# Differential attention: exponentials written to the score banks, both maps normalised from there, lambda applied in the same instruction

**Trace summary.** One profiled execution on the slowest core, in us unless ns is written; L12 is line 12 of the kernel. 1 busy time (PEld: TensorE's weight loads), 2 busy tenths in 40 slices (PEclk: granted clock), 3 DMA queues, 4 the chain that ended last, 5 costly groups with the idle time before them and its releaser, 6 DMA issues. The chain is left out here.

```text
span 3907.1 us, 49897 instructions
## 1 busy us (share of the span) xinstructions
PE 3601.4 (92%) x19658; PEld 2934.7 (75%) x19658; DVE 1652.6 (42%) x2665; ACT 910.5 (23%) x2424; POOL 1902.8 (49%) x733
## 2 busy tenths in 40 slices
PE   8899997799998899999957999998999998889999
PEld 6787874677775788878756888776888877678887
DVE  5522326898366411144375211355311326641114
ACT  2333333223134111011251111134101123411101
POOL 5444440523532455555644555532565553245554
PEclk9999995888998999999978999999999999899999
DMA  4236881244221222222202222221222221122222
GB/s 135 92 110 102 109 119 55 68 111 106 104 76 55 90 100 97 97 86 89 86 2 81 87 97 97 87 98 60 87 97 97 97 95 69 55 92 97 97 97 76
DMA packets 96732, 346.76 MB, mean 89 GB/s; under 512 B 27414, under 2 KB 46230, under 8 KB 61720
## 3 DMA queue, kind: packets, MB, share of 16 engines
q1 hardware_dynamic: 84176, 318.31, 27.4%
q10 hardware_dynamic: 12360, 25.70, 1.9%
HBM read 320.90 MB, written 18.87 MB: 87 GB/s over the span
## 5 line engine op out<-in xcount | busy, mean ns | idle before, releaser
L311 POOL CAST wh<-raw 128x2048 fp32r<-128x2048 f32 x269 | 515.7, 1917 | 1623.1 <-PE bank L353 1310.5
L313 POOL TENSOR_TENSOR wl<-raw,wh 128x2048 fp32r<-128x2048 f32 x269 | 1247.1, 4636 | 21.5
L351 PE MATMUL bank<-XTh,wh 128*128 128x512 f32 (+1 forms) x2448 | 951.0, 388 | 32.4 <-DVE XTl L1200 15.1
L352 PE MATMUL bank<-XTh,wl 128*128 128x512 f32 (+1 forms) x2448 | 935.7, 382 | 0.0
L353 PE MATMUL bank<-XTl,wh 128*128 128x512 f32 (+1 forms) x2448 | 935.4, 382 | 0.0
L351 PEld LDWEIGHTS bank<-XTh,wh 128*128 128x128 f32 x2448 | 467.5, 191 | 143.1 <-issue 30.5
L353 PEld LDWEIGHTS bank<-XTl,wh 128*128 128x128 f32 x2448 | 466.4, 191 | 89.8
L352 PEld LDWEIGHTS bank<-XTh,wl 128*128 128x128 f32 x2448 | 467.7, 191 | 84.6
L352 PE MATMUL bank<-wh,HTl 128*128 128x512 f32 x1024 | 403.4, 394 | 0.0
L351 PE MATMUL bank<-wh,HTh 128*128 128x512 f32 x1024 | 401.7, 392 | 0.0
L353 PE MATMUL bank<-wl,HTh 128*128 128x512 f32 x1024 | 397.4, 388 | 0.0
(11 more groups left out here) (375 smaller groups left out, 4143.0 us busy)
## 6 DMA issues: line engine op xcount, KB each, us to landing
raw<-in_weights SPq DMA_DIRECT2D x270, 1024.0 KB, 4.8
B<-bias_d ACTq DMA_DIRECT2D x8, 1024.0 KB, 5.6
B<-bias_a ACTq DMA_DIRECT2D x8, 512.0 KB, 13.4
bias_d<-O SPq DMA_DIRECT2D x16, 256.0 KB, 21.9
MO<-HS SPq DMA_DIRECT2D x64, 64.0 KB, 2.6
bc<-in_ln_g ACTq DMA_DIRECT2D x8, 512.0 KB, 6.8
bc<-in_ln_b ACTq DMA_DIRECT2D x8, 512.0 KB, 7.7
X<-in_x SPq DMA_DIRECT2D x4, 512.0 KB, 7.9
```

The source lines that it names most:

```text
L311: pool.tensor_copy(wh[s][:, :], raw[r][:, :]).then_inc(w_high.h, 1)
L313: pool.tensor_tensor(wl[s][:, :], raw[r][:, :], wh[s][:, :].bitcast(F32), ALU.subtract).then_inc(w_split.h, 1)
L351: nc.tensor.matmul(psum, sh, mh, start=first, stop=False)
L352: nc.tensor.matmul(psum, sl, mh, start=False, stop=False)
```

**Old kernel.**

- median time of 3 runs: 3903.22 us
- profiled execution, its own time: 3908.86 us
- its span in the profile: 3907.1 us
- TensorE matmul busy: 3601.4 us (92%)
- VectorE / ScalarE / GpSimd busy: 1652.6 / 910.5 / 1902.8 us (42% / 23% / 49%)
- the attention of layer 0 / of layer 3: about 1072 to 1270 us / 3215 to 3428 us of the span
- GpSimd L313 in the attention of layer 3: 8 times, 4.49 to 4.61 us each
- waits of TensorE over 1 us at the transposes (L1423) for L1583, ahead of the last two heads' blocks: layer 0: 1.63, 1.57, 4.22, 1.57 us
- the same, layer 3: 1.57, 5.74, 1.57, 4.22, 1.87 us
- granted clock 1186 to 1190, 1190 to 1194, 1194 to 1198 us: 0.81, 0.50, 0.84
- granted clock 3266 to 3270, 3270 to 3274, 3274 to 3278 us: 0.65, 0.50, 0.57
- granted clock 3336 to 3340, 3340 to 3344 us: 0.86, 0.72
- VectorE L1582, 512 columns, between 1085 and 1260 us: mean 486 ns
- VectorE L1569, 512 columns, same stretch: mean 691 ns
- ScalarE L1488, 512 columns, same stretch: mean 715 ns

**Reference program.**

```python
lam_full = jnp.exp(jnp.sum(lam32[0] * lam32[1])) - jnp.exp(jnp.sum(lam32[2] * lam32[3])) + lam_init
for blk in range(S // BLOCK):                       # 4 blocks of 128 queries
    qs, ke = blk * BLOCK, blk * BLOCK + BLOCK
    s = jnp.einsum('bmqd,bmkd->bmqk', q[:, :, qs:ke], k[:, :, :ke])
    s = jnp.where(rel >= 0, s + bias, -jnp.inf)
    a = jax.nn.softmax(s, axis=-1).reshape(B, H, 2, BLOCK, ke)
    a = a[:, :, 0] - lam_full * a[:, :, 1]
    outs.append(jnp.einsum('bhqk,bhkv->bhqv', a, v[:, :, :ke]))
o = rms_norm_2(jnp.concatenate(outs, axis=2), subln) * (1.0 - lam_init)
```

**Patch.** The exponentials are written into the PSUM banks that held the scores, and no longer over the biased scores in `SC`. The second map is scaled from its bank into `SC` by one instruction that multiplies by the reciprocal of the sum and by lambda; the separate product of these two is gone. The first map is read from its bank. Since the banks now hold the exponentials, the scores of block n wait until block n - 2 is normalised (`PNORM`), where they had waited for its bias addition (`SC_FREE`).

```diff
                             def scores(n):
                                 hh, b = n // 4, n % 4
-                                wait(SC_FREE, n - 1)
+                                wait(PNORM, n - 1)
...
                                 for m in range(2):
-                                    x = a.activation(SC[:, n % 2, m, 0:w], SC[:, n % 2, m, 0:w], ACT.Exp,
+                                    x = a.activation(PS[2 + 2 * (n % 2) + m][:, 0:w], SC[:, n % 2, m, 0:w], ACT.Exp,
                                                      bias=sa[:, n % 2, 2 + m:3 + m], accum_out=sa[:, n % 2, 4 + m:5 + m])
...
                                 link(v.reciprocal(sa[:, n % 2, 6:8], sa[:, n % 2, 4:6]))
-                                link(v.tensor_tensor(sa[:, n % 2, 7:8], sa[:, n % 2, 7:8], lam[:, 261:262], ALU.mult))
-                                link(v.tensor_scalar(SC[:, n % 2, 1, 0:w], SC[:, n % 2, 1, 0:w], sa[:, n % 2, 7:8], None, ALU.mult))
-                                v.scalar_tensor_tensor(SC[:, n % 2, 0, 0:w], SC[:, n % 2, 0, 0:w], sa[:, n % 2, 6:7],
+                                link(v.tensor_scalar(SC[:, n % 2, 1, 0:w], PS[3 + 2 * (n % 2)][:, 0:w], sa[:, n % 2, 7:8], lam[:, 261:262],
+                                                     ALU.mult, ALU.mult))
+                                v.scalar_tensor_tensor(SC[:, n % 2, 0, 0:w], PS[2 + 2 * (n % 2)][:, 0:w], sa[:, n % 2, 6:7],
                                                        SC[:, n % 2, 1, 0:w], ALU.mult, ALU.add).then_inc(PNORM.h, 1)
```

**Effect.** Run time went down by 1.0%.

The changed kernel took 3865.25 us, the median of 4 runs (3860.07 to 3869.64), against 3902.93 us for the kernel before (4 runs, 3900.70 to 3917.36). The ratio on record, worked out over the runs and not from the two medians, is 0.9899, with a 95% interval of 0.9874 to 0.9924; the medians lie 37.7 us apart. The prediction was 3876 us within 3866 to 3892.

What follows compares the result with a forecast made beforehand. TensorE's matmuls fill most of both stages, so slow VectorE costs time only where TensorE reaches the transposes first. About 22 us of waits plus 5 us of clock, with chain changes cancelling, gave 3876 us, within 3866 to 3892.

Steps and rivals of the forecast that it cites:

- the waits for the held instructions would go: In both differential attention stages, TensorE's nine long waits should go but for some 0.2 us each: about 22 us.
- the clock would give back 5 us: After the three longest waits the granted clock fell to 0.50 to 0.72 for four to eight microseconds; estimated 5 us back.
- the chain of one block would stay as long: Per block, a 158 ns instruction and some 40 ns link go; the 512-column scaling rises from 0.49 to about 0.69 us; these cancel.
- the new wait of the scores is free: The scores' new wait is for a block the transposes just ahead have waited for already, so it adds nothing.
- The other side: Bank-and-SBUF instructions held too, or last runs' chain longer: 64 blocks at 0.1 to 0.2 us more, 3912 us; slower 0.05.

**Why the kernel became faster, and why the prediction fell just short of it.**

**The main cause.** In the kernel before, three VectorE instructions that normalise a block (the 128x1 product, the scaling of the second map and the last instruction, which joins the maps) had all their tensors in SBUF. Where they met a GpSimd instruction they were held, that is, they lasted until it ended: the scaling up to 4.8 us where its own work is 0.29 to 0.49 us. GpSimd splits a weight chunk with a cast of 1.9 us and, 0.08 us later, a subtraction of 4.6 us, so one instruction of a block's chain was often caught by the first and the next by the second, and TensorE stood still at the transposes, where it needs the block. The change gives each of the two long instructions a PSUM bank among its operands, and neither was held again. The proof is the kernel before, diffed lines and all, with GpSimd's splits left out of these two stages: 3865.43 us, against 3865.25 us for the change and 3903 to 3909 us for the kernel before. TensorE never waited for GpSimd in these stretches of the kernel before, so leaving the splits out took away no other wait. With exponentials back in SBUF but the scaled map written to a bank it took 3865.18 us, so it is the place of VectorE's operands and nothing about ScalarE; with lambda folded in alone it took 3906.62 us beside 3909.34 us, so it is not the shorter chain.

The Trainium skill has the rule behind this in "SBUF — State Buffer", section "Who interferes with whom": VectorE has one SBUF port pair of its own and one that it shares with GpSimd; an instruction with two SBUF inputs contends with a GpSimd instruction that reads SBUF, one in a mode that uses both pairs for a single tensor contends with GpSimd too, and the one that comes second "fully blocks". The traces agree: the 128x1 product, with two SBUF inputs, was held up to 3.6 us; the reciprocal, with one, never passed 0.168 us; the reduction to the maxima, which also has one and nothing in a bank, never passed the 1.22 us that it takes with GpSimd idle; and the scaling from a bank never passed 0.81 us. So it is not enough that all tensors are in SBUF: the instructions that were held have two inputs there, or are the scaling from SBUF to SBUF. Who comes second cannot be read closer than about 0.05 us: a scaling listed at 1103.35 us, 0.03 us ahead of the subtraction, was the one held, while one listed 0.18 us ahead of it in another kernel was not.

**That the waits for the held instructions would go: right, and mis-sized.** The prediction summed the nine waits over 1 us of TensorE for the last normalising instruction, left 0.2 us of each, and got 22 us. TensorE's idle time in the filled runs, those in which the next run's projections fill it, fell by 28.2 us. The nine waits, 24.0 us together, went wholly. Three waits of 1.15 to 1.18 us one step further on, for ScalarE's copy of a transposed block that had come late, went too (3.5 us) and had been left out. The waits under a microsecond hardly changed, 2.5 us before and 2.1 after.

**That the clock would give back 5 us: right in kind, three times too small.** This is the term that failed most. The same matmuls took 16.2 us less busy time. Of this some 14 us is the clock, by an estimate from the trace of the kernel before (busy time times the missing share of the clock). Behind the three longest waits TensorE was busy for 20 us at a mean granted clock of 0.55 to 0.59, which cost 8.6 us and not 5. Behind three of the shorter waits (1.63, 1.57 and 1.87 us) it was busy for 12 us at 0.57 to 0.58, which cost 5.1 us; the prediction put these at nothing. Behind the other three waits of 1.57 us the clock stayed at 1.00. The remaining 2 to 3 us are not explained. Over whole runs the granted clock lay between 0.91 and 0.97 in five of the six before and is 1.00 in all of them after.

**That the chain of one block would stay as long: right in sum, wrong in its parts.** The product went (0.16 us and its link), and the scaling rose from 0.29 to 0.41 us at 128 columns and from 0.49 to 0.81 us at 512. The last run of each stage, which has nothing to fill TensorE and so feels every step of the chain, took 42.9 and 43.2 us before and 43.0 and 42.9 after. The sizes cancelled as forecast, but by some luck: the scaling was put at 0.29 us for 128 columns and 0.69 us for 512, as it was likened to a bias addition. With lambda folded in and both maps left in SBUF, these runs were some 0.9 us shorter in the trace.

**That the new wait of the scores is free: right.** The scores now wait until the block two before is normalised, which the transposes just ahead have waited for; the trace after shows no wait of TensorE for it.

**The other side** named in the prediction, that instructions reading a bank and an SBUF tensor are held as well or that exponentials written to the banks lengthen the last runs, did not occur: in 128 normalising instructions none passed 0.81 us, and the last runs stayed as long.

In sum, 27 us were forecast; 44.4 us went from the filled runs of the traces, and the medians lie 37.7 us apart. The two figures cannot be told apart more closely: the kernel before varied from 3900.70 to 3917.36 us between runs, and the rest of the kernel, whose code is the same, was some 5 us longer in the trace after. In another sitting the kernel before took 3909.34 us, and three kernels in which the two long instructions were not held about 3865.4 us, 44 us less. The direction and the mechanism held, the two terms of the gain were too small (22 us of waits where 28.2 went, 5 us of clock where 16.2 us of busy time went), and the time lay 0.75 us below the range.

**What to carry to other kernels.**

Where GpSimd works beside VectorE, look at the maximum of each VectorE line and not only at its median: a 0.4 us instruction with a 4.8 us maximum that ends with a GpSimd instruction is held, and here a PSUM operand, input or output, cured it even though the instruction's own time grows. Not every hold costs: one that falls into slack is free (4.49 us in the 384-column blocks without a wait), and the waits of 4.22 and 5.74 us came where two holds of over 1 us each hit one block in a row. Try first to free the instruction nearest to the engine that waits: with only the last one freed, and the scaling left in its quick form in SBUF, the kernel took 3859.46 us, a ratio of 0.9872 (0.9856 to 0.9889); with only the scaling freed it took 3866.70 us in the same sitting. Whether the former beats freeing both is not shown. And when short waits go, read the granted clock behind every one of them and not only behind the longest; here it was some 14 of the 44.4 us that came back.

**What the runs showed of the hardware that was not expected.**

- A scaling with a PSUM operand runs at half the rate of the same scaling from SBUF to SBUF: going from 128 to 512 columns adds 402 ns from a bank (350 to 752 ns) and 205 ns in SBUF (285 to 490 ns). The Trainium skill says in "VectorE: DVE Perf Modes", section "Why PSUM operands drop a tier", that a PSUM operand rules out the mode that uses both SBUF read ports and leaves fp32 at the 1x rate; both traces agree with it.
- A second multiplier that is a column of SBUF costs the scaling about 60 ns: 408 against 350 ns from a bank, and 345 against 285 ns in SBUF, at 128 columns. The instruction that it replaces took 158 ns and its link.
- The hold goes both ways. The GpSimd subtraction lasted 4.76 us where a scaling in SBUF had begun 0.18 us ahead of it, and 4.5 to 4.6 us where no such instruction was ahead; it lasted 4.84 us where the last instruction, itself held by the cast, had got in first. A head start of 0.03 us in the trace did not help VectorE: the scaling listed at 1103.35 us, ahead of the subtraction at 1103.38, was the one held.
